# VectorE's line of jobs in half-size pieces, taken in the middle of and behind each batch's dense matmuls

### What is the reference?

```python
h = x @ w_in                      # (8, 2048, 4608), x has 1024 columns
qa, ka, va, za, qb, kb, vb, zb, ga, gb = split(h)
ya = windowed_sink_attention(qa, ka, va, sink)          # 8 heads of 64
ya = (ya * silu(za)) @ w_proj_a
yb = global_attention(rope(rms(qb)), rope(rms(kb)), vb) # 8 heads of 64
yb = (yb * silu(zb)) @ w_proj_b
y = (sigmoid(ga + b_a) * ya + sigmoid(gb + b_b) * yb) @ w_out
out = layer_norm(DN_ALPHA * x + y, ln_g, ln_b)
```

### What does the change do?

`tick` keeps taking one job, now through `step_jobs`, which is also called by itself between the two halves of a batch's dense matmuls. The jobs are cut: `rec` and `final` become `rec`, `swap`, `final` and `close`, and `norm` and `store` of tiles 0 to 11 and 14 become four pieces of half a tile. The value of `quiet` that the middle call sees is that of the batch before.

```diff
--- before.py
+++ after.py
@@ -528,12 +528,15 @@
         jobs = []
         quiet = [False]
 
+        def step_jobs(force=False):
+            if jobs and (force or not quiet[0]):
+                jobs.pop(0)()
+
         def tick(force=False):
             now[0] += 1
             for fn in due.pop(now[0], []):
                 fn()
-            if jobs and (force or not quiet[0]):
-                jobs.pop(0)()
+            step_jobs(force)
             if bg:
                 bg.pop(0)[1]()
             elif slow:
@@ -626,8 +629,8 @@
                     affine("pool", LNG, ("LNG",), ALU.mult, 0, 2)
                     later(4, shift)
                 elif t < 15:
-                    gain(0, 2)
-                    jobs.append(store)
+                    gain(0, 1)
+                    jobs.extend([lambda: gain(1, 2), lambda: back(0, 1), store])
                 else:
                     gain(0, 1)
                     scale(1, 2)
@@ -642,7 +645,7 @@
                 send(0, 2)
 
             def store():
-                back(0, 2)
+                back(1, 2)
                 send(0, 2)
                 if t in x_next:
                     later(6, lambda: load_x(x_next[t]))
@@ -823,6 +826,8 @@
                          reads=[("TR", k), ("ESINK",)], writes=[("TR", k)])
                 s.op("dve", lambda e: e.reciprocal(out=D[:, k, :, :], in_=d.unsqueeze(1).to_broadcast([128, 2, 8])),
                      reads=[("TR", k)], writes=[("D", k, q, f) for q in range(4) for f in range(2)])
+
+            def swap():
                 for q in range(4):
                     o, f = q ^ 1, 1 - q % 2
                     s.op("dve", (lambda q, f, o: lambda e: e.tensor_copy(
@@ -833,12 +838,13 @@
                 s.op("dve", lambda e: e.transpose(
                     out=R[:], in_=D[:, k, :, :].rearrange("p f c -> p (f c)").unsqueeze(2).to_broadcast([128, 16, 32])),
                     reads=[("D", k, q, f) for q in range(4) for f in range(2)], writes=[("R",)])
+
+            def close():
                 tt("dve", sz, O[:, k, :], R[:], ALU.mult, [("O", k), ("R",), RG_SZ], [zk])
                 final_done.add((ch, Q))
                 its_done[0] += 1
 
-            jobs.append(rec)
-            jobs.append(final)
+            jobs.extend([rec, swap, final, close])
             return turn
 
         def make(its):
@@ -986,8 +992,10 @@
             share = rem * weights[i] / left_b[w] + carry
             n_mm = int(share)
             carry = share - n_mm
-            pump(n_mm)
             left_b[w] -= weights[i]
+            pump(n_mm // 2)
+            step_jobs()
+            pump(n_mm - n_mm // 2)
             quiet[0] = any(k < len(all_b) and all_b[k][1][0].kind == "A" for k in (i + 1, i + 2))
             tick()
             if i + 1 < len(all_b) and all_b[i + 1][0] != w:
```

### Where does the old version spend its time?

How to read it: one execution, slowest core, us unless ns; L and a number is a source line. 1 busy time by engine, 2 the same in 40 slices (tenths; PEclk the granted TensorE clock), 3 DMA queues, 4 the chain that set the end, 5 groups by cost and what they waited for, 6 DMA issues and landing times.

```text
span 647.2 us, 15066 instructions; the slowest of 8 cores (641.1 to 647.2 us)
## 1 busy us (share of the span) xinstructions
PE 596.5 (92%) x5128; PEld 236.9 (37%) x5128; DVE 374.1 (58%) x740; ACT 390.5 (60%) x515; POOL 126.3 (20%) x193
## 2 busy tenths in 40 slices
PE   2889988999999999999999799999999999999990
PEld 0346632333333333333333233333333333344440
DVE  3188861235665536356755756377677555588367
ACT  0156568887976676766766376767686777711220
POOL 2267733021011001011111001101211010022022
PEclk9889999999999999999999899999999999999995
DMA  8986908666146434433375246544862443158003
GB/s 125 149 154 93 140 2 160 99 103 131 18 69 113 66 48 54 64 51 53 51 128 104 51 60 145 106 62 87 177 179 27 105 64 48 23 150 170 7 1 130
DMA packets 26779, 57.71 MB, mean 89 GB/s; under 512 B 3024, under 2 KB 5200, under 8 KB 26448
## 3 DMA queue, kind: packets, MB, share of 16 engines
q0 software_dynamic: 21520, 39.36, 41.9%
q1 hardware_dynamic: 5184, 17.38, 7.9%
HBM read 86.65 MB, written 8.39 MB: 147 GB/s over the span
## 4 chain that ended last, share of the span: by engine, by line
PE 78%; DVE 6%; issue 5%; DMA 5%; ACT 4%; POOL 1%; DVEq 0%; ACTq 0%; SPq 0%; POOLq 0%
PE PS L257 78%; ACT PT L266 3%; DMA SZ<-ws 2%; DMA T<-x 1%; DMA XT<-xT 1%; DVE QB L272 1%; DVE STT L573 1%; PE PS L411 1%; DVE T L272 1%; ACT G L266 1%; DVE G L272 1%; DVE WR L269 0%; DVE QA L272 0%; POOL T L269 0%; DVE T L269 0%
## 5 line engine op out<-in xcount | busy, mean ns | idle before, releaser
L266 ACT ACTIVATE PT<-PS 128x1024 bf16<-128x1024 f32 (+1 forms) x304 | 293.5, 1017 | 98.6 <-PE PS L257 97.6
L257 PE MATMUL PS<-XT,WROT 128*128 128x512 bf16 x896 | 219.5, 381 | 4.0 <-DVE G L272 3.4
L257 PEld LDWEIGHTS PS<-XT,WROT 128*128 128x128 bf16 x896 | 77.4, 98 | 117.8 <-issue 42.9
L276 POOL DMA_DIRECT2D WROT<-wg x100 | 53.4, 536 | 335.1 <-PE PS L257 327.1
L257 PE MATMUL PS<-PT,VX 128*32 128x512 bf16 (+3 forms) x1376 | 97.8, 359 | 1.1 <-ACT WR L266 0.9
L257 PE MATMUL PS<-QB,KB 64*128 64x512 bf16 x512 | 80.4, 381 | 5.9 <-ACT PT L266 5.3
L272 DVE SCALAR_TENSOR_TENSOR G<-G,PS 128x512 f32<-128x512 f32 x64 | 43.0, 683 | 68.3 <-PE PS L257 68.2
L266 ACT ACTIVATE G<-PS,CVH 128x512 f32<-128x512 f32 x64 | 44.1, 688 | 61.8 <-PE PS L257 61.8
L257 PE MATMUL PS<-SZ,XT 128*128 128x384 bf16 (+1 forms) x256 | 58.0, 372 | 15.7 <-DMA XT<-xT 15.6
L257 PE MATMUL PS<-SZ,WR 128*128 128x512 bf16 x256 | 65.0, 384 | 5.5 <-DVE T L272 3.4
L257 PE MATMUL PS<-WR,T 128*128 128x512 bf16 x256 | 60.7, 380 | 0.4 <-DVE T L269 0.2
(11 more groups left out here) (68 smaller groups left out, 443.8 us busy)
## 6 DMA issues: line engine op xcount, KB each, us to landing
WROT<-wg POOLq DMA_DIRECT2D x100, 256.0 KB, 4.4
T<-x SPq DMA_DIRECT2D x8, 512.0 KB, 5.6
out<-T SPq DMA_DIRECT2D x8, 512.0 KB, 2.9
QB<-x SPq DMA_DIRECT2D x6, 512.0 KB, 5.7
out<-QB SPq DMA_DIRECT2D x6, 512.0 KB, 4.0
SZ<-ws POOLq DMA_DIRECT2D x8, 256.0 KB, 8.7
XT<-xT POOLq DMA_DIRECT2D x2, 1024.0 KB, 9.8
WR<-wo POOLq DMA_DIRECT2D x8, 256.0 KB, 5.1
```

Of the source, the lines that this page charges most:

```text
L257: s.op("pe", lambda e: e.matmul(out, lhsT=lhsT, rhs=rhs, start=start, stop=stop, skip_group_check=skip), reads=reads, writes=writes)
L266: s.op("act", lambda e: e.activation(out=out, in_=in_, func=func, **kw), reads=reads, writes=writes)
L276: s.op(eng, lambda e: e.dma_start(out=out, in_=in_), reads=reads, writes=writes, dma=True)
```

### How long did it take before?

| what | value |
|---|---|
| median of 3 runs (lowest to highest) | 648.05 us (647.26 to 649.5) |
| the profiled execution, its own time | 649.01 us |
| its span on the slowest core (core 4) | 647.2 us |
| spans of cores 0, 1, 2, 3 | 641.8, 644.0, 644.3, 644.4 us |
| spans of cores 5, 6, 7 | 641.1, 642.6, 644.3 us |
| TensorE, ScalarE, VectorE busy on core 4 | 596.5, 390.5, 374.1 us |
| TensorE busy from 350 to 450 us | 96.60 of 100 us |
| VectorE, gain or back of a whole tile, 128x1024 | 1,280 and 1,274 ns |
| VectorE, gain of half a tile, 128x512 | 744 ns |
| all waits of TensorE for VectorE behind 90 us | 8.1 us |

### What happened to the run time?

New time over old: 0.9942, so faster.

The changed kernel takes 645.73 us, the median of 20 runs, where 20 runs of the kernel before on the same chip have a median of 649.59 us. The ratio is 0.9942, with a 95% interval of 0.9930 to 0.9954: faster by 0.6%, or 3.9 us. In three of each twenty runs the kernel was in a slower state (674.6 to 741.5 us); ratios, and means over executions, leave these out. The execution that was profiled took 644.85 us.

A forecast was written before the change was run, and what follows sets the result against it. TensorE was taken to bound the kernel behind the start. Core 4 gains 3.4 us idle plus about 1.6 of clock, but the slowest core only 3.5 to 4, less about 0.3: 648.05 - 3.6 = 644.4 us, range 641.8 to 648.2.

The forecast's parts named there:

- the drain: At the kernel's end, half-size jobs on VectorE, 744 ns per half against 1,280 whole, give back about 0.3 us.
- the cap: Core 1 gains only about 2.2 us and its kind then end last, so the slowest core falls by 3.5 to 4.
- The clock: TensorE of core 4 runs 4.00 us at 0.72 and 6.00 at 0.91; about 1.6 us to be won.
- The way to slower: Middle jobs delay dense-bank evacuation by about 0.1 us in some 30 batches, load no earlier: 651 us; slower given 0.11.
- The step that was off: Last tile's first gain enters VectorE's new middle slot; its store sends near 337 us, the load some 10 us earlier.

### Why was the prediction right?

The main cause of the gain is one load of x, the one for the tile whose output rows are computed near 354 us. Before, it stood in SyncE's queue behind the store of another tile, whose last VectorE pass started only at 347.6 us, and it left the queue at 349.4 us. The forecast said that cutting the jobs would put that store, and so the load, ahead of the attention items' jobs. It did: the load left at 341.0 us (at 336.2 to 341.0 over the cores, before at 346.9 to 349.9), no core's VectorE waited for it, and TensorE of the slowest core was busy 50.00 us of the 50 from 350 to 400 us, where it had been busy 46.60. Moving this load alone ahead of the store, in the kernel before and with nothing else changed, gave 644.3 us against 650.3 (ratio 0.9912, interval 0.9890 to 0.9933). Putting the store back to its old moment in the changed kernel gave 649.8 us, ratio 0.9996. So the load is enough for the gain and the gain needs it.

- **The size.** 3.6 us were forecast: the slowest core would gain about 5, but cores with a smaller stall would then end last, which left 3.5 to 4, less the drain. Measured were 3.9 us by the medians of 20 runs (649.59 to 645.73). Over 17 executions of each kernel the mean of the eight cores fell by 2.0 us and the slowest by 4.0. So the mechanism of the cap is borne out, but the forecast did not work out its size, and here it was in part lucky: the core that it names would have ended at 644.0 - 2.2 = 641.8 us, ahead of the 642.2 that it gives core 4. By the profile before, core 7 would end last, at 644.3 us less its own stall of 1.2 us, and the slowest core would fall by 4.1 us.
- **The clock.** About 1.6 us of the slowest core's gain were put down to the granted TensorE clock, which was 0.91 in 6 us and 0.72 in the next 4, a mix of the levels of 2.4 and 1.2 GHz, behind a stall of 3.4 us. After, it is 1.00 in both stretches on every core. Before, core 1, with a stall of 2.2 us and no fall, ended 3.2 us ahead of core 4; stall and clock together make it 5.0 - 2.2 = 2.8 us, which fits. When the store was put back, the clock fell on five cores, which spanned 646.2 us on average, and stayed on three, which spanned 643.4. The cores also differ in their stalls and at the start, so this bears out that the clock weighs in, not the exact 1.6 us.
- **The drain.** 0.3 us were to be lost there, as two halves cost more than one whole. From the start of TensorE's last unbroken run of matmuls to the end it is 28.3 us, before 27.9: 0.4 us. The trace has 1.41 us for two halves of a pass and 1.28 us for the whole. The Trainium skill, "VectorE: DVE Perf Modes", in its section on the TRN2 errata, says that VectorE operations that read SBUF pay a fixed extra latency in each instruction, so that many small ones pay it many times; the trace agrees, with 0.13 us more for the cut.
- **The way to slower.** Jobs in the middle were feared to delay the emptying of dense banks. With pieces it hardly happened: about 0.1 us in some 30 batches was the fear, and TensorE's waits for VectorE are 3.8 us in the gates before and after, and 1.2 us for three other kinds of tiles (`SZ`, `QB`, `PT`), before 0.7. With whole jobs taken twice a batch it did: 4.9 us for those three, and 649.6 us in all (ratio 1.0002), though the x load was early there too.
- **The step that was off.** The forecast had the store move up because the last tile's first pass gets into the new slot in the middle of the matmuls. The middle is not needed: with the pieces taken two at a time behind the matmuls the load was as early, 342.2 us on the slowest core, and the kernel took 645.1 us (ratio 0.9932, interval 0.9911 to 0.9952). What counts is that two jobs are taken in a batch, so that the second tile's first pass runs before the batches around an attention item in which no job is taken, right behind the first tile's at 317.0 us and not at 329.4. The forecast also spread the second tile's remaining three jobs over one and a half batches, to about 337 us; they ran in a row and were done at 335.2. The load was then to leave some 10 us earlier; it left 8.4 earlier, because it waited 5.3 us for a store to land.

Left open: whether the pieces cost something beyond the drain. The load moved alone has the lower ratio, 0.9912 against 0.9942, but the two were not run side by side and their intervals meet. On one chip, the mean of the cores was 641.6 us with the load alone moved (4 executions) and 642.2 with pieces taken two at a time (5); the drain explains 0.4 us of that.

### What carries over to other kernels?

Where a list of put-off work also issues DMAs, its order is the order of a DMA queue: a store that waits for a late compute step holds the loads behind it, even one whose buffer is long free (here the load left at 349.4 us on core 4, and near 337 once it stood ahead of the store). Look among the waits of the busiest engine for one that goes back to a load, as TensorE's wait for VectorE did here; follow that load back to what stands ahead of it in its queue, and try moving just that one before cutting the work itself. And when a list is emptied faster, see how much of it then falls ahead of the steps that free a buffer for the busiest engine: two whole passes of 1.28 us in a row cost TensorE 1.46 us.

### What did the runs show of the hardware?

The cores of one execution take the same late load very differently: in the profile before, where it names that wait, VectorE waited 4.6 us on core 4, 3.0 on core 1, 1.8 on core 5 and 1.4 on core 0, and only core 4 lost clock behind it (0.72 from 362 to 366 us). With the store put back, five of the eight cores lost clock. Which core ends last changes from one execution to the next: in 17 executions of the kernel before, each of the eight did so at least once. As the slowest core counts, a late load whose removal shortened the mean of the cores by 2.0 us cost the kernel 4.0.
